# Zero matmuls on TensorE at the hand-overs ahead of the experts, in a two-layer hybrid trunk

**Profile.** One profiled execution on the slowest core, in us unless ns is written; L12 is line 12 of the kernel. 1 busy time (PEld: TensorE's weight loads), 2 busy tenths in 40 slices (PEclk: granted clock), 3 DMA queues, 4 the chain that ended last, 5 costly groups with the idle time before them and its releaser, 6 DMA issues.

```text
span 1537.7 us, 20755 instructions
## 1 busy us (share of the span) xinstructions
PE 1477.0 (96%) x7803; PEld 1270.1 (83%) x7803; DVE 1173.6 (76%) x903; ACT 972.5 (63%) x791; POOL 36.2 (2%) x39
## 2 busy tenths in 40 slices
PE   6999989999899879999999999999999999999996
PEld 6898779999788768888888888888888888888884
DVE  3589665445644579897898898898888978978997
ACT  4565534434355438777777777778678678767762
POOL 2000100000000010000000000000000000000020
PEclk9999999999999889999999999999999999999998
DMA  9543289545453239999999999999999999999992
GB/s 326 184 140 122 89 305 357 193 164 185 168 168 136 83 110 370 403 372 380 400 377 362 407 370 366 407 374 365 402 379 359 404 383 365 394 393 361 384 401 99
DMA packets 152888, 461.60 MB, mean 300 GB/s; under 512 B 7407, under 2 KB 29999, under 8 KB 152848
## 3 DMA queue, kind: packets, MB, share of 16 engines
q1 hardware_dynamic: 147056, 439.72, 76.3%
q0 software_dynamic: 5792, 21.34, 4.0%
HBM read 444.71 MB, written 16.32 MB: 300 GB/s over the span
## 4 chain that ended last, share of the span: by engine, by line
PE 90%; DVE 6%; ACT 2%; issue 1%; DMA 1%; SPq 0%; DVEq 0%; ACTq 0%
PE ps L1407 87%; PE ps L1852 2%; DVE w_lo L863 1%; DMA raw<-in_even_w_in_dram 1%; DVE stat L940 1%; ACT w_hi L574 1%; DVE xn L948 1%; DVE xn L955 0%; PE ps L1832 0%; DVE t_lo L869 0%; DVE xn L968 0%; PE ps L1497 0%; ACT arena L609 0%; PE ps L1433 0%; ACT arena L630 0%
## 5 line engine op out<-in xcount | busy, mean ns | idle before, releaser
L863 DVE TENSOR_TENSOR w_lo<-raw,w_hi 128x2048 fp32r<-128x2048 f32 x240 | 540.4, 2285 | 82.6 <-ACT w_hi L574 82.5
L574 ACT ACTIVATE w_hi<-raw 128x2048 fp32r<-128x2048 f32 x240 | 451.7, 1915 | 126.3 <-PE ps L1407 116.7
L863 DVE TENSOR_TENSOR spare<-raw,spare 128x2048 fp32r<-128x2048 f32 x168 | 377.8, 2286 | 72.0 <-ACT spare L574 72.0
L1407 PE MATMUL ps<-spare,t_hi 128*128 128x512 f32 x1344 | 415.3, 390 | 0.0
L1407 PE MATMUL ps<-w_hi,t_hi 128*128 128x512 f32 x872 | 345.4, 396 | 7.9 <-DVE t_lo L869 3.5
L574 ACT ACTIVATE spare<-raw 128x2048 fp32r<-128x2048 f32 x168 | 318.1, 1917 | 40.4 <-PE ps L1407 25.5
L1407 PE MATMUL ps<-w_hi,t_lo 128*128 128x512 f32 x872 | 341.9, 392 | 0.0
L1407 PE MATMUL ps<-w_lo,t_hi 128*128 128x512 f32 x872 | 341.4, 392 | 0.0
L1407 PEld LDWEIGHTS ps<-spare,t_hi 128*128 128x128 f32 x1344 | 251.1, 188 | 51.3
L1407 PE MATMUL ps<-spare,t_lo 128*128 128x512 f32 x672 | 261.6, 389 | 0.0
L1407 PE MATMUL ps<-t_hi,w_hi 128*128 128x256 f32 x672 | 194.5, 289 | 6.2 <-DVE w_lo L1078 3.1
(11 more groups left out here) (221 smaller groups left out, 868.6 us busy)
## 6 DMA issues: line engine op xcount, KB each, us to landing
raw<-in_moe_w_in_dram SPq DMA_DIRECT2D x224, 1024.0 KB, 7.6
raw<-in_moe_w_down_dram SPq DMA_DIRECT2D x112, 1024.0 KB, 8.3
raw<-in_ffn_w_in_dram SPq DMA_DIRECT2D x22, 1024.0 KB, 5.3
raw<-in_even_w_in_dram SPq DMA_DIRECT2D x17, 1024.0 KB, 11.1
raw<-in_odd_w_qkv_dram SPq DMA_DIRECT2D x12, 1024.0 KB, 5.0
raw<-in_ffn_w_down_dram SPq DMA_DIRECT2D x11, 1024.0 KB, 5.0
rows_by_slot<-arena POOLq DMA_DIRECT2D x1, 8704.0 KB, 34.0
raw<-in_even_w_out_dram SPq DMA_DIRECT2D x6, 1024.0 KB, 4.9
```

Of the source, the lines that this page charges most:

```text
L574: act.activation(cut_hi[cut_slot(n)], raw[:, n % RAW, :], ACT.Copy).then_inc(hi_done, 1)
L863: dve.tensor_tensor(cut_lo[slot], raw[:, n % RAW, :], cut_hi[slot].bitcast(F32), ALU.subtract).then_inc(lo_done, 1)
L1407: return pe.matmul(o, a, b, start=start, stop=True, skip_group_check=True)
```

**Old kernel.**

| what | value |
|---|---|
| median of three runs | 1536.0 us |
| the profiled execution's own time | 1539.5 us |
| span of its profile | 1537.7 us |
| mean granted TensorE clock | 0.984 |
| TensorE matmuls busy | 1477.0 us (96% of the span) |
| VectorE busy | 1173.6 us (76%) |
| ScalarE busy | 972.5 us (63%) |
| DMA | 461.60 MB, 300 GB/s over the span |
| chain of waits that ended last, share of the span | TensorE 90%, VectorE 6%, ScalarE 2%, issue 1%, DMA 1% |

**Task.**

```python
for l in range(DEPTH):                       # DEPTH = 2
    if l % 2 == 0:
        h = even_mixer(x, even_w_in, ..., even_w_out, rel_bias)
    else:
        h = odd_mixer(x, odd_w_qkv, odd_w_out, rel_bias)
    x = layer_norm(ALPHA * x + h, ln_mix_g[l], ln_mix_b[l])
    if l % 2 == 0:
        f = swiglu(x, ffn_w_in, ffn_w_down)                     # 1024 -> 2 x 2816 -> 1024
    else:
        f = moe_swiglu(x, moe_router, moe_w_in, moe_w_down)     # 8 experts, 1024 -> 2 x 3584 -> 1024, top 2
    x = layer_norm(ALPHA * x + f, ln_ffn_g[l], ln_ffn_b[l])
```

**Patch.**

`pass_time(bank, count)` issues `count` matmuls of a 128 x 128 zero tile with a 128 x 512 zero tile, in BF16, into a PSUM bank that holds nothing needed at that point. The matmuls wait for no semaphore and nothing waits for them by one; they stand in TensorE's own order ahead of the waits named in the diff. 91 of them are added in all: 25 at the beginning, 9 at the layer norm ahead of the dense feed-forward, 17 at the one behind it, 12 in the odd layer's attention and output projection, 10 at its layer norm, 18 around the router and the gather.

```diff
+        PAUSES = {0: [(3, 8), (3, 4), (3, 9)], 3: [(4, 0), (2, 9), (2, 0)], 4: [(6, 3), (0, 14), (2, 0)], 7: [(6, 0), (0, 10), (2, 0)]}
...
+            def pass_time(bank, count):
+
+                for _ in range(count):
+                    mm(ps[:, bank, :], zt[:, 0:P], zt[:, :], start=True)
...
             def turn_x(n, after):
 
-                turn_parts(n, xn, ready=lambda t, half: pe.wait_ge(x_new, 2 * after + 2 * t + half + 1))
+                def ready(t, half):
+                    if half == 0:
+                        pass_time(*PAUSES[n][t])
+                    pe.wait_ge(x_new, 2 * after + 2 * t + half + 1)
+
+                turn_parts(n, xn, ready=ready)
+                pass_time(*PAUSES[n][TT])
...
                             if (n, half, j, k) == (0, 0, 0, 2):
+                                pass_time(3, 4)
                                 arrive()
...
             pe.wait_ge(set_up, 1)
-            turn_parts(0, xn, ready=lambda t, half: pe.wait_ge(x_in[t], 32 if t == 0 else 16))
+            def x_ready(t, half):
+                if half == 0:
+                    pass_time(*PAUSES[0][t])
+                pe.wait_ge(x_in[t], 32 if t == 0 else 16)
+
+            turn_parts(0, xn, ready=x_ready)
+            pass_time(*PAUSES[0][TT])
...
             s = 2 * len(ODD) - ODD_FROM
             attention_step(s)
             s += 1
+            pass_time(0, 4)
             for u in range(2):
...
             attention_step(s)
+            pass_time(4, 5)
             pe.wait_ge(att_sb, 6)
             turn_parts(6, mix_o, col0=512)
+            pass_time(6, 3)
             project_out(2, 6, range(2, 4), before=4)
             turn_x(7, 2 * TT)
...
             to_tokens(NE, 2, rt_ps)
 
+            pass_time(2, 10)
             pe.wait_ge(rt_dve, 2)
             mm(ps[:, 5, 0:NE], strict, lg[:, 7, 0:NE], start=True)
...
             def gather():
 
+                pass_time(2, 3)
                 pe.wait_ge(pm_sb, 2)
...
             gather()
+            pass_time(2, 5)
 
             pe.wait_ge(rt_dve, 4)
```

**Estimate beforehand.** TensorE was taken to bound the kernel where the change acts. Losses of 5.5, about 8 and about 2 us made some 15 us recoverable; less a fifth, 12 us, giving 1524 us, range 1518 to 1532.

**After the run.** Change in run time: -0.49%.

The changed kernel takes 1529.17 us (median of five runs, 1526.31 to 1529.95) against 1536.0 us before (median of five, 1534.87 to 1536.82). The ratio is 0.9951 with a 95% interval of 0.9938 to 0.9963: a real gain of about 7 us, half a per cent. The profiled execution was the fastest of the five: 1526.31 us, span 1524.5 us, mean granted clock 0.996 instead of 0.984.

The account below looks back on a forecast made before the run.

Parts of the forecast that it names:

- Time won ahead of the experts reaches the end: Experts behind the hand-overs are TensorE's too; 90% of the chain that ended last is TensorE work.
- The clock would be held at most hand-overs, not all: At the hand-overs, zero matmuls fill gaps only in part; three stretches of 4 us had clock 0.54, 0.50, 0.59.
- The zero blocks would fall into idle time: At the hand-overs, nearly all of the 91 matmuls' estimated 20 us falls into waits; a few blocks overrun by tenths.
- The opposite outcome: At the hand-overs, half-clock blocks take 39 us, gaps swallow about 33; near 1542 us; slower by over 0.2%: chance 0.07.
- 15 us recoverable: All hand-overs and first projection: 5.5 us, about 8 us and about 2 us, if every block holds the clock.
- 12 us after a deduction: Whole kernel: gain expected after taking a fifth off the some 15 us that could come back.
- 13 of the 15 us: Later hand-overs: 5.5 us in three slow stretches, about 8 us in those beside them and the other hand-overs.
- One term: Router, named with the odd layer's entry and attention among other hand-overs, together with neighbouring stretches losing about 8 us.
- The beginning's 2 us: First projection, slow until 21.7 us: about 2 us lost that could come back.

Follow-up runs that it names:

- later blocks only: Changed kernel without the beginning's 25 zero matmuls, keeping the 66 at later hand-overs: 1530.18 us, ratio 0.9959 to the kernel before.

**Why the prediction was right in direction and in its range, and what it mis-sized.**

The forecast was 1524 us in a range of 1518 to 1532 us, a gain of 12 us; measured were 1529.17 us against 1536.0 us, a gain of 6.8 us. The direction was right and the range held, but the gain forecast was 1.8 times the measured one.

The main cause is shown. TensorE waits at the hand-overs of the layers (4.47 us at one layer norm), its clock falls from 2.4 to 1.2 GHz in the wait or shortly behind it, and the next microseconds of work run at half speed. Zero matmuls in the waits keep the clock up at most of them. With matmuls of 8 columns instead of 512 in the same places, and in the same number, the kernel took 1537.06 us against 1535.87 us before (ratio 1.0008, 0.9998 to 1.0018); with the whole blocks 1529.17 us (ratio 0.9951). The Trainium skill says in "TensorE: Matmul & The Clock Gate", section "The HAM clock gate", that the throttled clock is the default and activity releases it; the traces agree: the first eight zero matmuls of the kernel take 3.60 us, 14 of the same behind the dense feed-forward 3.19 us. Operands of zeros count as activity here.

The time per stretch, worked out by subtracting the starts of the chain's pieces (us; "first" and "second" are two executions of the same kernel):

| stretch, from the start of one piece to that of the next | before, first (1539.5) | before, second (1537.0) | changed, first (1526.3) | changed, second (1532.2) | later blocks only (1531.3) |
|---|---|---|---|---|---|
| up to the first projection's main part | 17.26 | 17.22 | 16.62 | 18.30 | 16.59 |
| from there to the feed-forward | 198.24 | 198.55 | 194.46 | 197.52 | 198.40 |
| its entry and the rest of it, to the odd layer | 199.20 | 197.90 | 197.10 | 197.10 | 197.10 |
| odd layer to its output projection | 121.52 | 118.78 | 118.15 | 118.22 | 118.22 |
| output projection, norm, router, to the gather | 29.37 | 30.14 | 27.24 | 28.02 | 28.01 |
| gather to the experts | 8.13 | 8.25 | 6.95 | 6.89 | 6.89 |
| experts to the end | 963.98 | 964.26 | 963.98 | 964.35 | 964.29 |

Point by point:

- Time won ahead of the experts reaches the end: right. The experts' stretch is 964.0 to 964.35 us in all these executions.
- The clock would be held at most hand-overs, not all: right. The two layer norms ahead of the feed-forward and the odd layer, the attention and the output projection run at 1.00 in both traces of the changed kernel. The gather does not (clock 0.67 and 0.90 in the two windows of 4 us from 552 us on, an estimated 4 x 0.33 + 4 x 0.10 = 1.7 us still lost): its 32 matmuls take 5.38 us instead of 6.55 us, 1.2 us regained.
- The zero blocks would fall into idle time, and some run past their wait by tenths: right but for the last. In the first trace some of the wait was left behind nearly every block: 0.23 us at the input, 1.26 us and 1.45 us at two layer norms, 0.77 us at the router, 0.33 us at the gather. Only behind the second block of the beginning is there none, and there the path runs over the arrival of the weights. The opposite outcome, blocks at half clock that outlast the waits and lift nothing (1542 us), did not come: only the first eight ran at half clock, and in the second trace the four behind them (1.91 us). The forecast set blocks of 9 and 14 against waits of about 4.5 us; only the wait behind the dense feed-forward is that long (4.47 us), the one ahead of it, with 9, is 3.21 us.
- The sum, 15 us recoverable and 12 us after a deduction: mis-sized, the gain was 6.8 us (1536.0 - 1529.17). The step that failed was to take the slow stretches of one execution as those of the kernel. That execution took 1539.5 us, 3.5 us above the median of 1536.0 us from which the 12 us were taken off. A second trace of the kernel before, at 1536.98 us, had no slow stretch in the attention (3.85 us instead of 5.44 us for the same 16 matmuls) and a shorter one at the feed-forward's entry. From it to the second trace of the changed kernel the blocks win 0.8 us from the feed-forward to the odd layer, 0.6 us up to the output projection, 2.1 us up to the gather and 1.4 us behind it, 4.8 us; from the first trace of the one to the first trace of the other the same stretches win 2.1, 3.3, 1.4 and 1.2 us, 8.0 us. The later blocks alone measured 1530.18 us against 1535.87 us, a gain of 5.7 us where the forecast had some 10 us for them (13 of the 15 us, less a fifth). The choice of the execution explains about half of that gap: between the two first traces, the costly one of the kernel before among them, the later blocks win 8.0 us, and this too is less than 10 us, as the gather stays slow in part and the router was not on the path.
- One term was not on the path. The forecast counted the router among the slow stretches. The router's matmuls were slow at the start (0.41 us each at half clock, 0.28 us now), but from the cut of the turned parts ahead of the router to the gather the chain takes 11.36 us before (554.23 to 565.59) and 11.29 us after (542.28 to 553.57): it runs over VectorE there.
- The beginning's 2 us: seen in a trace, not in the medians. The first projection took 24.40 us instead of 26.35 us in the changed kernel's first trace, and 25.88 us in the second, where the weights came 1.7 us later and the clock fell about a microsecond behind that longer wait. The beginning's blocks alone gave 1536.93 us against 1535.87 us (ratio 0.9997 to 1.0017), and with a longer last block 1535.29 us against 1536.64 us (0.9981 to 1.0001). Beside the later blocks they add 0.7 to 1.0 us (1530.18 to 1529.49 and 1529.17 us), within the spread of the runs. In the one trace of the beginning's blocks alone nothing is lost again later: against the second trace of the kernel before it starts the projection 0.84 us later, wins 2.33 us from there to the feed-forward, and all later stretches agree within 0.05 us, so 1.4 us are left. That the first weights arrive at different times (the projection's main part starts at 15.92 to 18.30 us in the eight traces) hides part of what the blocks win; whether something is lost in the slower executions stays open.
- Of the 13.2 us between the two traces that were compared first, 2.2 us belong to no block: 1.6 us is the scan, at half clock in one and not in the other after the same wait, and 0.64 us the arrival of the first weights. Whether the scan was spared because it came earlier, to which the beginning's blocks add 1.95 us, is not shown. The changed kernel's first trace was as lucky (1526.3 us at a median of 1529.2 us) as that of the kernel before was unlucky (1539.5 us at 1536.0 us).

**What to carry to other kernels.**

Where TensorE waits some microseconds at a hand-over and the matmuls behind it start at half clock, work in the wait that keeps TensorE busy and ends before the wait does is worth having: here 66 zero matmuls won 5.7 of 1536 us. Size such a gain from two or more traces, or at least check how far the profiled execution lies from the median, since the falls of the clock differ between executions of one program. Count only slow stretches that stand in the chain of waits.

**What the runs showed of the hardware.**

- A wait much shorter than those at the layer norms can cost the clock, or not. The same wait of 1.81 us in the scan, between work at full clock, was followed by a fall in six of eight traces (clock 0.57 to 0.72 in the four microseconds from 168 us) and by none in two, the ones in which it came earliest (164.7 and 165.4 us against 166.8 us or later). The Trainium skill says in "TensorE: Matmul & The Clock Gate", section "The HAM clock gate", that the window of the activity monitor runs free and does not start anew with the kernel; the six and two traces fit that, but do not prove it.
- Nine of 43 runs of the unchanged kernel took 1539.2 to 1540.2 us, and none lay between 1538.2 and 1539.1 us: where the clock falls seems to come in patterns, not as even noise. Two traces near 1539 us, of the kernel before and of the one with 8-column zero matmuls, share theirs: the attention's 16 matmuls took 5.44 us in both, and 3.85 us in the second trace of the kernel before.
- Zero matmuls in BF16 held the clock for FP32R work behind them: 14 of them, 0.23 us apart, took 3.19 us of a wait, and the transposes behind the 1.45 us that were left of it ran at full clock (1.32 us instead of 1.97 us).
- The granted clock of the profile does not show the slow start. In the kernel before it reads 1.00 from 18 to 22 us, while the matmuls of the first projection start 0.21 us apart until 21.7 us and 0.12 us apart behind it:

```profile
18.00:22.00 4.00, 4.00 (x22) 4.00 (x21) 2.29 (x1) 3.19 (x2) 0.00 (x0) 1.00 1.05 387
```

```profile
20.84 0.41 PE L1407 MATMUL ps<-t_lo,w_hi 128*128 128x256 f32 x1
21.05 0.41 PE L1407 MATMUL ps<-t_hi,w_lo 128*128 128x256 f32 x1
...
22.20 0.28 PE L1407 MATMUL ps<-t_hi,w_hi 128*128 128x256 f32 x1
22.32 0.28 PE L1407 MATMUL ps<-t_lo,w_hi 128*128 128x256 f32 x1
```
